# RWKV branch: scaling of r moved from VectorE to GpSimd, and the group norm of the pair before moved ahead of the convolution of v

### What is the reference?

```python
def rwkv7_branch(z, ...):
    zs = centred_dwconv(z[..., :RW_SHIFT_COLS], conv_w).astype(f32)
    gate = z[..., RW_SHIFT_COLS:].astype(f32)
    r, k, v, wd, ad = _split(zs, (BRANCH_W,) * 3 + (2 * RW_W_LORA, 2 * RW_A_LORA))
    ...
    y = rwkv7_scan(hd(_to_dirs(r, r)), hd(_to_dirs(decay[0], decay[1])),
                   hd(_to_dirs(k_mod[0], k_mod[1])), hd(_to_dirs(v, v)),
                   hd(_to_dirs(-kk, -kk)), hd(_to_dirs(kk * alpha[0], kk * alpha[1])))
    y = _sum_dirs(y)
    mu = jnp.mean(y, axis=-1, keepdims=True)
    var = jnp.mean(jnp.square(y - mu), axis=-1, keepdims=True)
    y = ((y - mu) * lax.rsqrt(var + RW_GN_EPS)).reshape(B, L, BRANCH_W) * ln_g + ln_b
    k_bonus = 0.5 * (k_mod[0] + k_mod[1])
    bonus = jnp.sum(hd(r * k_bonus * r_k), axis=-1, keepdims=True) * hd(v)
    y = y + bonus.reshape(B, L, BRANCH_W)
    return (y * jax.nn.silu(gate)).astype(z.dtype), v_first
```

### What does the change do?

The two multiplications of AR's half `sr` with r, for both directions, leave VectorE's list and are made by GpSimd, after its sum for the bonus. `norm_vector` of the pair before leaves its place behind the masks and powers of group 0 and stands ahead of the convolution of v in the preparation. The two pieces of scratch that the norm uses now lie side by side. TensorE's first scores of a pair wait until VectorE has convolved v, where they waited until ScalarE had copied the raw v out of PSUM.

```diff
--- before.py
+++ after.py
@@ -1478,8 +1478,7 @@
 
         def norm_tmp(p, i):
 
-            at = (COLS, 3072 + 4 * CH)[i]
-            return work[(p + 1) % 2][:, at:at + 512]
+            return work[(p + 1) % 2][:, COLS + 512 * i:COLS + 512 * i + 512]
 
         keep = keep_masks(st, nc.gpsimd, g)
 
@@ -1545,6 +1544,10 @@
                     gp.memset(t, 0.0).then_inc(*padded.up())
             gp.wait_ge(mixed_k.sem, 2 * p + 2)
             gp.tensor_tensor(tmp, excl0[:, X0:], excl1[:, X0:], ALU.add).then_inc(*bonus_in.up())
+            gp.wait_ge(mixed_in.sem, 6 + 9 * p + 6)
+            for d in range(2):
+                gp.wait_ge(grown.sem, 4 * p + 3 + d)
+                gp.tensor_tensor(AR[d][:, :, sr], AR[d][:, :, sr], by_chunk(r[:, :]), ALU.mult).then_inc(*scaled_r.up())
 
         def group_gpsimd(gp, G):
             L = Lane(G)
@@ -1706,7 +1709,7 @@
                 if L.q == 0:
                     pe.wait_ge(built.sem, 6 * (L.p + 1))
                     pe.wait_ge(scaled_r.sem, 2 * (L.p + 1))
-                    pe.wait_ge(copied.sem, copies_done(L.p, 2))
+                    pe.wait_ge(mixed_in.sem, 6 + 9 * (L.p + 1))
                 elif L.q == 1:
                     pe.wait_ge(gated.sem, 2 * (L.p + 1))
                     pe.wait_ge(capped.sem, 3 * (L.p + 1))
@@ -2501,10 +2504,6 @@
                                             ALU.add).then_inc(*n_cent.up())
             if new:
                 convolve(ve, r, p, raw_x, copies_done(p, 1))
-                ve.wait_ge(*mixed_in.now())
-                for d in range(2):
-                    ve.wait_ge(grown.sem, 4 * p + 3 + d)
-                    ve.tensor_tensor(AR[d][:, :, sr], AR[d][:, :, sr], by_chunk(r[:, :]), ALU.mult).then_inc(*scaled_r.up())
                 ve.wait_ge(rooted.sem, 2 * p + 2)
                 ve.scalar_tensor_tensor(kk[:, s0], kx[:, s0], vec["k_k"][:, p:p + 1], nrm[:, s0], ALU.mult,
                                         ALU.mult).then_inc(*keyed.up())
@@ -2517,10 +2516,10 @@
                 ve.wait_ge(bonus_in.sem, 2 * p + 1)
                 ve.wait_ge(*mixed_in.now())
                 ve.scalar_tensor_tensor(tmp, tmp, vec["r_k"][:, p:p + 1], r[:, X0:], ALU.mult, ALU.mult).then_inc(*bonus_in.up())
+            if old:
+                norm_vector(ve, p - 1)
             if new:
                 convolve(ve, v, p + 8, raw_z, copies_done(p, 2))
-            elif old:
-                norm_vector(ve, p - 1)
 
         def bonus_vector(ve, p):
             ve.wait_ge(*mixed_in.now())
@@ -2550,8 +2549,6 @@
                 masks_vector(ve, G, 0)
                 masks_vector(ve, G, 1)
                 powers_vector(ve, G)
-                if p:
-                    norm_vector(ve, p - 1)
                 bonus_vector(ve, p)
                 for q in range(GROUPS):
                     G = GROUPS * p + q
```

### What does the profiler show before the change?

One profiled execution on the slowest core, in us unless ns is written; L12 is line 12 of the kernel. 1 busy time (PEld: TensorE's weight loads), 2 busy tenths in 40 slices (PEclk: granted clock), 3 DMA queues, 4 the chain that ended last, 5 costly groups with the idle time before them and its releaser, 6 DMA issues. The chain is left out here.

```text
span 3863.9 us, 62763 instructions
## 1 busy us (share of the span) xinstructions
PE 3653.2 (95%) x26140; PEld 1925.7 (50%) x26140; DVE 2219.9 (57%) x3855; ACT 1113.3 (29%) x2370; POOL 581.1 (15%) x716
## 2 busy tenths in 40 slices
PE   8999999999999989999979999998999969999998
PEld 4565765677675734545544333343444434333343
DVE  2233333666666645346658666664567778665664
ACT  2343322443443411025531111113253421111113
POOL 4231001110111022100100211110122200111110
PEclk9999999999999999999989999999999989999999
DMA  5101101000001052120048999996311249999996
GB/s 113 28 28 41 29 18 56 18 13 19 13 20 32 16 170 72 31 46 1 1 180 317 356 345 338 341 344 235 102 39 33 98 180 329 349 349 332 346 342 226
DMA packets 267097, 574.23 MB, mean 149 GB/s; under 512 B 49040, under 2 KB 123696, under 8 KB 266816
## 3 DMA queue, kind: packets, MB, share of 16 engines
q1 hardware_dynamic: 249472, 512.54, 37.6%
q0 software_dynamic: 9504, 34.61, 3.9%
q10 hardware_dynamic: 7840, 23.07, 1.6%
HBM read 521.93 MB, written 48.23 MB: 148 GB/s over the span
## 5 line engine op out<-in xcount | busy, mean ns | idle before, releaser
L4367 PE MATMUL bank<-ring,m_hidden_T 128*128 128x512 f32 x1024 | 449.2, 595 | 1.5 <-ACT m_hidden_T L4566 1.5
L4367 PEld LDWEIGHTS bank<-ring,m_hidden_T 128*128 128x128 f32 x1024 | 191.5, 190 | 232.2 <-issue 227.8
L4381 PE MATMUL bank<-ring,m_chosen 128*64 128x512 f32 x832 | 188.7, 595 | 4.0 <-POOL m_chosen L4946 4.0
L4381 PE MATMUL bank<-X,m_chosen 128*64 128x512 f32 x832 | 187.3, 592 | 0.0
L1623 PE MATMUL bank<-hnT,first_block 128*128 128x336 f32 (+3 forms) x544 | 179.0, 481 | 7.3 <-PEq L102 7.3
L4367 PE MATMUL bank<-ring,m_picked_T 128*128 128x512 f32 x384 | 173.2, 608 | 4.4 <-ACT m_picked_T L4548 2.4
L4786 DVE TENSOR_TENSOR m_junk<-bank,m_junk 128x512 f32<-128x512 f32 x26 | 18.0, 691 | 264.9 <-PE bank L4381 264.9
L4561 ACT ACTIVATE m_hidden<-m_junk 128x512 f32<-128x512 f32 x26 | 16.4, 632 | 444.3 <-DVE m_junk L4800 444.3
L1623 PEld LDWEIGHTS bank<-hnT,first_block 128*128 128x128 f32 x544 | 101.5, 191 | 65.6 <-issue 19.8
L3305 PE MATMUL bank<-a_weights,xT 128*128 128x512 f32 x256 | 126.4, 621 | 5.3 <-DMA a_weights<-in_attn_w_o 4.9
L4763 DVE TENSOR_TENSOR X<-ring 128x1024 f32<-128x1024 f32 x104 | 122.4, 1218 | 0.0
(11 more groups left out here) (679 smaller groups left out, 7564.3 us busy)
## 6 DMA issues: line engine op xcount, KB each, us to landing
ring<-in_moe_w_gate_up SPq DMA_DIRECT2D x90, 2048.0 KB, 9.7
ring<-in_moe_w_down SPq DMA_DIRECT2D x256, 512.0 KB, 4.9
ring<-in_moe_w_gate_up SPq DMA_DIRECT2D x96, 512.0 KB, 8.3
m_second_ring<-in_moe_w_gate_up SPq DMA_DIRECT2D x14, 2048.0 KB, 12.9
first_block<-in_w_in SPq DMA_DIRECT2D x23, 512.0 KB, 3.9
w_block<-in_w_in SPq DMA_DIRECT2D x19, 512.0 KB, 4.2
x_rows<-X ACTq DMA_DIRECT2D x2, 4096.0 KB, 17.6
ring<-y_rows SPq DMA_DIRECT2D x16, 512.0 KB, 8.7
```

The lines of the kernel that those rows point to most:

```text
L4367: m = pe.matmul(banks[j][:, :], lhsT[:, (i % 8) * P:(i % 8 + 1) * P], ring[:, i, j, :], start=i % 8 == 0, stop=i % 8 == KD - 1)
L4381: m = pe.matmul(bank[tok[half], :], tokens_(j), weights(j)[:, 512 * half:512 * half + 512], start=j == 0, stop=j == 3)
```

### How fast was the old version?

| | |
|---|---|
| median of 3 runs | 3865.03 us (3864.69 to 3865.69) |
| time of the profiled execution | 3865.69 us |
| span of its profile | 3863.9 us |
| mean granted TensorE clock | 0.977 |
| TensorE matmul busy | 3653.2 us (95%) |
| VectorE busy | 2219.9 us (57%) |
| ScalarE busy | 1113.3 us (29%) |
| GpSimd busy | 581.1 us (15%) |

### What was expected?

TensorE was taken to bound the kernel where the change acts; VectorE's 6.4 us against 2.8 us of slack delays scores 3.6 us in three pairs (10.7 us), plus 0.6 us in the first: about 11 us, 3876 us, range 3866 to 3881.

### What happened to the run time?

Change in run time: +0.52%.

| | before | after |
|---|---|---|
| median of 5 runs | 3865.03 us (3864.69 to 3867.64) | 3886.05 us (3883.24 to 3888.82) |
| ratio, 95% interval | | 1.0052 (1.0041 to 1.0062) |
| time of the profiled execution | 3865.69 us | 3884.46 us |
| span of its profile | 3863.9 us | 3882.7 us |
| TensorE matmul busy | 3653.2 us | 3660.2 us |

A forecast was written before the change was run, and what follows sets the result against it.

The forecast's parts named there:

- TensorE bounds this place, and VectorE has 2.8 us of slack: Second pair, before the first scores: TensorE runs without a gap, VectorE waits; work taken from VectorE is worth nothing by itself.
- GpSimd's two operations cost VectorE 4.6 us: Ahead of the convolution of v: two GpSimd multiplies of 128x1088 slow VectorE's simultaneous SBUF work by about 4.6 us.
- Without GpSimd's disturbance the rest, 1.8 us more on VectorE, fits into the slack: Ahead of the convolution of v: norm adds 4.5 us, scalings remove 2.41, waiting 0.33; +1.8 us fits about 2.8 us.
- VectorE's whole delay was put at 6.4 us: VectorE up to the end of the convolution of v: list changes plus GpSimd's disturbance sum to 6.4 us.
- The two parts together pass the slack: Before the scores in pairs two to four: 6.4 us more on VectorE against 2.8 us of slack.
- TensorE starts the scores 3.6 us later in three pairs and 0.6 us in the first, 11 us: First scores: 3.6 us late in each of three pairs, 10.7 us; first pair, without norm, 0.6 us; together about 11 us.
- And with that the sum ends: Whole kernel: the late scores, about 11 us, were the entire forecast loss, giving 3876 us; no further term was added.
- The room that the norm leaves behind the scores gives nothing back: Behind the scores: the place the norm leaves free gains nothing, as TensorE's gate projection fills it.

### Why was the prediction wrong in size, with the right direction?

The prediction said 3876 us, 11 us more than before, in a range of 3866 to 3881 us. The measured time is 3886.05 us, 21 us more (ratio 1.0052, 1.0041 to 1.0062).

The main cause of the outcome: GpSimd's two multiplications of 128x1088 stretch two of VectorE's from 1.28 us each to 3.46 and 3.57 us, and together with the norm, now ahead of the convolution of v, this pushes VectorE past the time at which TensorE needs it. The branch takes its heads in four pairs, and the last three have a norm of the pair before them. In each of these three TensorE stands still for 3.1 us, and then runs for some microseconds at 1.2 instead of 2.4 GHz. With GpSimd multiplying only one chunk of 17, and the scaling of the others left out, the kernel took 3865.68 us, the time of before.

- *TensorE bounds this place, and VectorE has 2.8 us of slack.* Right. With the norm back in its old place and GpSimd still scaling, VectorE lost 4.5 us to GpSimd and saved 2.4, stayed inside the slack, and the kernel took 3866.38 us, which can't be told from before (ratio 1.0003, 0.9994 to 1.0013).
- *GpSimd's two operations cost VectorE 4.6 us.* Right: 3.46 and 3.57 us less two times 1.28 are 4.5 us. It was read from the one VectorE operation of the kernel before that took 3447 ns beside a GpSimd addition; a mean over the eight operations of that line would have hidden it. The lengths also say how the two engines may share. GpSimd took 2.48 us for a difference of the same size in the kernel before, with VectorE out of its way, and takes 3.5 us for each multiplication now. That fits if it first waits for the VectorE operation of 1.3 us that is under way, and the engines then take turns, one whole instruction each. The Trainium skill, "SBUF — State Buffer", Who interferes with whom, has this as a rule: a VectorE instruction with two SBUF inputs contends with a GpSimd instruction that reads SBUF, for a pair of ports that is an exclusive lock. The lengths here agree.
- *Without GpSimd's disturbance the rest, 1.8 us more on VectorE, fits into the slack.* Right, as the 3865.68 us with one chunk of 17 show. VectorE's whole delay was put at 6.4 us and came out at 5.9: in the second pair the convolution of v ends at 890.14 us after and at 881.38 before, of which 2.9 us had been lost ahead of this place.
- *The two parts together pass the slack.* Right. The norm alone in its new place (scaling left on VectorE) gave 3869.40 us, the scaling alone on GpSimd 3866.38 us, and both 3886.05 us. The losses of 3.9 and 0.8 us, of which the second is within the scatter, do not add up to 21, as both parts draw on the same slack.
- *TensorE starts the scores 3.6 us later in three pairs and 0.6 us in the first, 11 us.* Nearly right: the lag grew by 3.15 us in each of the three and by 0.52 us in the first, 10.0 us. With the clock kept up by unread products in the idle stretch the kernel took 3876.22 us, the predicted time.
- *And with that the sum ends.* This is the step that failed. The sum had the idle stretch and put at nothing, without a reason, what it does to TensorE's clock. The kernel before is at a granted clock of 1.00 in this place, where TensorE has no idle time ahead of the scores. Behind 3.08 us of idle time the mean granted clock was 0.67, 0.68 and 0.81 over the next 9 to 10.5 us, and the same products took 7.6 us more in the three pairs. Three unread products in each idle stretch, which leave VectorE's delay as it is, took 9.8 us off the median (3886.05 to 3876.22), and the products behind the scores were at their old length again.
- *The room that the norm leaves behind the scores gives nothing back.* Right: at full clock that stretch is as long as before (7.44 us in the run with the norm ahead and the scaling on VectorE, 7.45 us before).

The time at which TensorE takes up the scores also hangs on the wait that the change moved. With TensorE waiting for the raw v again, as before, and all the rest of the change in place, the kernel took 3874.18 us: the delay of VectorE alone costs 9.2 us, and the new wait turns them into 21.

The wait (10.0 us) and the clock (7.6 us) make 17.6 of the 21.0 us. The rest stays open: in the traces 1.2 us were there ahead of the first changed place, some 2 us lie in short gaps of TensorE between the pairs, without a releaser, and later stages give 1.9 us back; and the runs of one and the same kernel scatter by several microseconds (3861.14 to 3870.40 in 25 runs of the kernel before), so it can't be told apart here.

### What carries over to other kernels?

Moving elementwise work from VectorE to GpSimd frees VectorE only if it is not at work on two SBUF operands meanwhile: here 2.4 us of work moved cost 4.5 us, so look in the trace of before for one operation that is much longer than its line's other ones, and see what GpSimd did then. Sum the additions to VectorE's list up to the next place where TensorE needs it, and hold them against the slack there; two parts that cost 0.8 and 3.9 us alone cost 21 us together. Where TensorE comes to stand still in a place that was dense, count the stretch and also slower products behind it; a wait that stands ahead of work which does not need it makes that stretch longer.

### What did the runs show of the hardware?

- The granted clock behind an idle stretch of TensorE, in one profiled execution of each kernel: behind 0.4 us (unread products ahead of it) and 1.15 us it stayed at 1.00 in all three pairs; behind 1.65 us it fell in two of three pairs (0.76, 0.77 and 1.00 as means of the next 6 to 7 us); behind 3.08 us it fell in all three (0.67, 0.68, 0.81 over the next 9 to 10.5 us). Behind equal idle stretches TensorE works through the same list of products, so the length of the stretch does not settle alone how much it loses; what else does is not shown.
- At full clock the gate product of 512 columns took 1.12 to 1.13 us, and 2.07 us in the low stretch.
- Products that nobody reads, 2.7 us in each of three idle stretches, made the whole kernel 9.8 us faster.
